# Hymba-style encoder layer in fp32 on 8 cores: memory scores from queries times transposed key weights, one load of the memory, output in three part sums, heavy tiles two by two

### What is the reference?

```python
def hybrid_layer(h, mem, ...):                      # h 1x512x4096, mem 1x256x4096, all f32
    u = rmsnorm(h, pre_g)
    q_att, k_att, v_att, x_lru, q_mem, z_att, z_lru, z_mem = split(u @ w_in)   # w_in 4096x9216
    y_att = windowed_gqa_sink(rope(q_att), rope(k_att), v_att, sink)   # 16 heads of 128, 4 kv heads, +-128 tokens
    y_lru = rglru(conv4(x_lru), forward) + rglru(conv4(x_lru), backward)  # 1024 wide, over all tokens
    y_mem = memory_cross_attention(q_mem, mem, mem_g, w_mem_kv)
    y = concat(rmsnorm(y_att) * silu(z_att), rmsnorm(y_lru) * silu(z_lru), rmsnorm(y_mem) * silu(z_mem))
    return h + rmsnorm(y @ w_out, post_g)           # w_out 4096x4096

def memory_cross_attention(q, mem, mem_g, w_mem_kv):  # 4 heads of 256, 256 memory tokens, w_mem_kv 4096x2048
    km, vm = split(rmsnorm(mem, mem_g) @ w_mem_kv)
    p = softmax(q @ km.T * 256 ** -0.5)
    return p @ vm
```

### What does the change do?

Memory keys are no heavy units any more: own queries (64 rows, 4 heads) times the transposed key weights give rows of 4096, in 16 jobs of 4 light units each; these rows are transposed, scaled by the memory's gain, and multiplied with the memory, which now is loaded once, in f32. The same tiles of the memory, transposed on TensorE, give the rows for the values. The output projection is done in three part sums (recurrent, memory, attention), and the parts are added on VectorE. Heavy units come two by two, with 6, 14, 10 and 10 light ones behind each pair; heavy and light units have rings of their own (3 slots, and 8 slots for light ones, 20 late). The first three light blocks change halves from unit to unit. In the last part of the work two output units are one load of 512 KB. The output gains are applied by channel when rows are packed, and are no longer loaded as 128x16x128.

```diff
-    for h, per in ((H_LRU, 3), (H_LRU + 1, 4), (H_K, 3), (H_V, 2), (H_MEM, 1)):
-        lights = first if h == H_LRU else [next(later) for _ in range(per * KT)]
...
-            order.append(("H", h, k))
-            upto = per * (k + 1) - (held if k < KT - 1 else 0)
-            while used < upto:
-                order.append(("L",) + lights[used])
-                used += 1
...
+PER_LRU1, PER_KV = 7, 5
+def order_of_units():
+    def whole(jobs):
+        return [("L", j, n) for j in jobs for n in range(job_units(j))]
+    first = [("L", j, k) for k in range(KT) for j in range(3)]
+    values = [("L", j, k) for k in range(KT) for j in (J_MV, J_MV + 1)]
+    lights = iter(first + whole(range(3, J_MV)) + values + whole(range(J_OL2, J_END)))
+    for h, per in ((H_LRU, 3), (H_LRU + 1, PER_LRU1), (H_K, PER_KV), (H_V, PER_KV)):
+        for k in range(0, KT, 2):
+            order += [("H", h, k), ("H", h, k + 1)]
+            order += [next(lights) for _ in range(2 * per)]
+    return order + list(lights)
...
+LOAD_AHEAD, SPLIT_AHEAD = (7, 4), 4
+LOADS = sorted(range(N), key=lambda u: u - (LOAD_AHEAD[HEAVY_INDEX[u] % 2] + 0.5 if u in HEAVY_INDEX else 0))
+HR, LR, LR_MORE = 3, 8, 12
...
-                half = k % 2 * OWN
-                return pe.matmul(bank[half:half + OWN, :], rows, w, start=(k < 2), stop=(k >= KT - 2))
+                if j < J_MK:
+                    half = (i + (j if j < 3 else 0)) % 2 * OWN
+                    return pe.matmul(bank[half:half + OWN, :], own_f[:, i, :], w, start=(i < 2), stop=(i >= KT - 2))
+                if j < J_OL:
+                    dt, e = i // 2, i % 2
+                    head = 2 * ((j - J_MK) % 2) + e
+                    return pe.matmul(bank[e * OWN:(e + 1) * OWN, :], qmT[:, head, dt, :], w, start=(dt == 0), stop=(dt == 1))
...
+                _, _, count, part = out_job(j)
+                if i % 8 == 0:
+                    pe.wait_ge(y_packed, (1, 2, 3)[part] + i // 8)
+                y = (y_pk_l, y_pk_m, y_pk_a)[part]
+                return pe.matmul(bank[half:half + OWN, :], y[:, i, :], w, start=(i < 2), stop=(i >= count - 2))
...
+                for m, e in enumerate(MK_AT):
+                    if i == e + 3:
+                        for c in range(4):
+                            tr = pe.transpose(S[1][:, c * P:(c + 1) * P], mk_rows[:, m % 2, c * P:(c + 1) * P], ident[:, :])
+                    if i == e + 5:
+                        for c in range(4):
+                            mm = pe.matmul(S[0][:, pair * N_MEM:(pair + 1) * N_MEM], mk_T[:, m % 2, c, :],
+                                           m_raw[:, 4 * cb + c, :], start=(m == 0 and c == 0), ...)
+                for r, s in enumerate(RV_AT):
+                    if i == s - RV_LEAD:
+                        for kk in range(2):
+                            for t in range(2):
+                                tr = pe.transpose(S[1][:, c * P:(c + 1) * P], m_raw[:, 2 * r + kk, t * P:(t + 1) * P], ident[:, :])
+                    if i == s - RV_LEAD + 2:
+                        for kk in range(2):
+                            for t in range(2):
+                                mm = pe.matmul(o, mrow[:, r % 2, 2 * kk + t, :], pmT[:, t, :, :], ...)
-                    for t in range(2):
-                        pe.matmul(o, mrow_hi[:, slot, t, c], pm_hi[:, t, :, :], start=(t == 0), stop=False)
-                        pe.matmul(o, mrow_hi[:, slot, t, c], pm_lo[:, t, :, :], start=False, stop=False)
-                        mm = pe.matmul(o, mrow_lo[:, slot, t, c], pm_hi[:, t, :, :], start=False, stop=(t == 1))
...
+                if more:
+                    dve.tensor_tensor(light_rows(j), light_rows(j), l_sum[:, :, :], ALU.add).then_inc(light_out, 1)
```

More of the change, by code:

```diff
@@ L59, with out_job, job_units @@
 W_Q, W_K, W_V, W_LRU, W_QMEM, W_Z, W_BLOCKS = 0, 4, 5, 6, 8, 10, 18
[L61 to L68, removed]
+H_LRU, H_K, H_V, H_END = 0, 2, 3, 4
+X_COL = [W_QMEM, W_QMEM + 1, W_Q, W_Q + 1, W_Q + 2, W_Q + 3, W_Z + 4, W_Z + 5, W_Z + 6, W_Z + 7,
+         W_Z, W_Z + 1, W_Z + 2, W_Z + 3]
+J_QM, J_Q, J_ZL, J_ZM, J_ZA, J_MK = 0, 2, 6, 8, 10, 14
+OL_FIRST = 4
+J_OL, J_MV, J_OL2, J_OM, J_OA, J_END = 30, 34, 36, 40, 48, 56
+MK_JOBS = J_OL - J_MK
+def out_job(j):
+    if j < J_MV:
+        return j - J_OL, 16, 8, 0
+    if j < J_OM:
+        return OL_FIRST + j - J_OL2, 16, 8, 0
+    if j < J_OA:
+        return j - J_OM, 24, 8, 1
+    return j - J_OA, 0, 16, 2
+def job_units(j):
+    if j < J_MK:
+        return KT
+    if j < J_OL:
+        return 4
+    if J_MV <= j < J_OL2:
+        return KT
+    return out_job(j)[2]
+WIDTHS = dict(pre=KT, memg=KT, gain=KT, convw=32, convb=8, ba=16, bx=16, lam=16, sink=HP, start=16, end=8,
+              startrot=8, cos=ROT, sin=ROT)
 AT = {}
@@ L150, with hymba @@
 DECAY_AT = 10
[L151 to L181, removed]
+LRU_AT = [B_AT + 5 + 18 * t for t in range(4)] + [C_AT + 3 + 14 * t for t in range(4)]
+YLRU_AT = C_AT + 62
+MQ_AT = C_AT + 64
+GATE_LRU_AT = C_AT + 66
+ZLRU_AT = MQ_AT + 1
+M_LOAD_AT = [C_AT + 3 + 3 * q for q in range(8)]
+M_SQ_AT = C_AT + 60
+M_RMS_AT = C_AT + 79
+MK_AT = [job_end(J_MK + m) // 2 for m in range(MK_JOBS)]
+SOFT_AT = MK_AT[-1] + 8
+assert MK_AT[0] + 2 > M_RMS_AT
+R_RING = 8
+RV_AT = [UNIT_OF["L", J_MV, 2 * r] // 2 for r in range(PAIRS)]
+RV_LEAD = 6
+assert RV_AT[0] - RV_LEAD >= SOFT_AT + 4
+ZMEM_AT = C_AT + 100
+GATE_MEM_AT = job_end(J_MV + 1) // 2 + LAG + 1
+KROPE_AT = V_AT + 8
+QTURN_AT = max(D_AT, GATE_MEM_AT + 12)
+VTURN_AT = QTURN_AT + 2
+ATT_AT = [QTURN_AT + 3 + j for j in range(HP)]
+ZATT_AT = QTURN_AT + 4
+GATE_ATT_AT = ATT_AT[-1] + 7
+FIN_AT = D_AT + 20
+def hymba(nc, xT, memT, params, rope_kc, rope_ks, w_in, w_mk, w_mv, w_out, lru_w, band, ident_c, pairsum_c, x_own,
+          post_c, out):
     ctx = ExitStack()
@@ L217, in hymba @@
[L217 to L239, removed]
+        SLOT = KT * 2 * OWN * 4
+        x_at, x3_at, r_at = base, base + KEY_SLOTS * SLOT, base + CORES * SLOT
@@ new lines, in hymba @@
+        x_hl = Region(x_at, r_at)("x_hl", [P, CORES, KT, 2, OWN], F32R)
+        R = Region(r_at, top)
+        raw_h_at = R.now
+        raw_h = R("raw_h", [P, HR, BW])
+        w_lo = Region(raw_h_at, R.now)("w_lo", [P, HR, BW], F32R)
+        w_hi = R("w_hi", [P, HR, BW], F32R)
+        raw_l = R("raw_l", [P, LR, BW])
+        own_at = R.now
+        own_f = R("own_f", [P, KT, OWN])
+        o_pk = Region(own_at, R.now)("o_pk", [P, HEADS, P])
+        par = R("par", [P, N_PAR])
+        ones = R("ones", [P, P])
@@ L286, in hymba @@
         l_n = R("l_n", [P, 2, SEQ])
-        x_sq = at(lru_at, "x_sq", [P, 2, SEQ])
-        x_acc = at(used["x_sq"], "x_acc", [P, SEQ])
-        own_sq = at(used["x_acc"], "own_sq", [P, 2, OWN])
-        xo_pk = at(xc_at, "xo_pk", [P, HEADS, P])
-        post_pk = at(used["xo_pk"], "post_pk", [P, HEADS, P])
-        assert used["post_pk"] <= R.now
+        t_end = R.now
+        T = Region(t_at, lru_at)
+        x_raw = T("x_raw", [P, 2, 2, SEQ])
+        T = Region(lru_at, t_end)
+        x_sq = T("x_sq", [P, 2, SEQ])
+        x_acc = T("x_acc", [P, SEQ])
+        own_sq = T("own_sq", [P, 2, OWN])
+        rope_t = T("rope_t", [P, HP, ROT])
+        T = Region(t_at, t_end)
+        kT = T("kT", [P, KV_HEADS, KEYS])
+        rot = T("rot", [ROT, 2, KEYS])
+        rope_c = T("rope_c", [ROT, KEYS])
+        rope_s = T("rope_s", [ROT, KEYS])
+        mask = T("mask", [P, KEYS])
+        m_rstd_bc = T("m_rstd_bc", [P, N_MEM])
+        mp = T("mp", [P, 2, N_MEM])
+        pmT = T("pmT", [P, 2, 2, P])
+        mrow = T("mrow", [P, 2, 4, P])
+        y_pk_l = T("y_pk_l", [P, LRU_TILES, OWN])
+        y_pk_m = T("y_pk_m", [P, 8, OWN])
+        T = Region(x3_at, r_at)
+        m_raw = T("m_raw", [P, KT, N_MEM])
+        rows_za = T("rows_za", [P, HP, P])
+        y_rows_l = T("y_rows_l", [P, 4, P])
+        y_rows_m = T("y_rows_m", [P, 4, P])
+        mk_at = T.now
+        mk_rows = T("mk_rows", [P, 2, BW])
+        mk_T = T("mk_T", [P, 2, 4, P])
+        rv = Region(mk_at, T.now)("rv", [P, R_RING, N_MEM])
+        T = Region(mk_at, T.now)
+        m_sq = T("m_sq", [P, 2, N_MEM])
+        m_acc = T("m_acc", [P, N_MEM])
+        T = Region(x_at, x3_at)
+        raw_more = T("raw_more", [P, LR_MORE, BW])
+        vT = T("vT", [P, KV_HEADS, KEYS])
+        v_rows = T("v_rows", [P, 3, BW])
+        qT = T("qT", [P, HP, P])
+        probs = T("probs", [P, 4, KEYS])
+        pT = T("pT", [P, 12, P])
+        y_rows_a = T("y_rows_a", [P, HP, P])
+        y_pk_a = T("y_pk_a", [P, HEADS, OWN])
+        zt_a = T("zt_a", [P, HP, P])
+        l_sum = T("l_sum", [P, 2, P])
+        xo_pk = T("xo_pk", [P, HEADS, P])
+        post_pk = T("post_pk", [P, HEADS, P])
         H = [ctx.enter_context(nc.psum_tensor(f"heavy{n}", [P, BW], F32)) for n in range(4)]
@@ L377, in hymba @@
+        fills, landing = {}, []
+        for n in range(len(LIGHT_UNITS)):
+            if n and joined(n - 1):
+                landing.append(landing[n - 1])
```

(199 more changed lines are left out.)

890 lines of the change are left out of this document (335 added, 555 removed).

### What does the profiler show before the change?

The page is one execution under the profiler, slowest core; times in us unless marked ns, Lnnn a source line. Parts: engine busy times, 40 slices in busy tenths (PEclk is TensorE's granted clock), DMA queues, the critical chain, the costliest instruction groups (busy, mean ns, idle before and its releaser), DMA issues.

```text
span 1050.6 us, 12127 instructions; the slowest of 8 cores (1045.2 to 1050.6 us)
## 1 busy us (share of the span) xinstructions
PE 1006.4 (96%) x4404; PEld 534.6 (51%) x4404; DVE 317.8 (30%) x537; ACT 343.3 (33%) x616; POOL 168.6 (16%) x166
## 2 busy tenths in 40 slices
PE   7999999999999999999998999999899999999996
PEld 4555555455555555555665666666554465222221
DVE  3442235233333334434322495431222000000001
ACT  4433442433432244344323575432312232001000
POOL 2222220102122021121003360100000320000000
PEclk9999999999999999999999999999989999999998
DMA  8998887788897899988899966569899999999996
GB/s 258 271 274 270 269 251 208 216 251 246 243 274 220 239 244 257 266 225 261 250 282 308 297 198 182 153 200 275 286 294 298 317 320 315 311 314 314 314 315 226
DMA packets 148954, 276.07 MB, mean 263 GB/s; under 512 B 16224, under 2 KB 20896, under 8 KB 148512
## 3 DMA queue, kind: packets, MB, share of 16 engines
q1 hardware_dynamic: 148752, 275.17, 87.8%
q10 hardware_dynamic: 144, 0.13, 0.1%
HBM read 274.19 MB, written 1.05 MB: 262 GB/s over the span
## 4 chain that ended last, share of the span: by engine, by line
PE 73%; DMA 22%; DVE 2%; ACT 1%; issue 1%; SPq 0%; DVEq 0%; ACTq 0%
PE light L504 22%; PE heavy L544 14%; PE heavy L545 11%; PE heavy L546 11%; DMA w_raw<-w_out 10%; DMA w_raw<-w_in 5%; DMA w_raw<-w_mem 5%; PE heavy L504 3%; PE side L587 3%; PE side L504 2%; PE side L492 2%; DMA raw_more<-w_out 2%; DVE w_lo L999 1%; PE heavy L697 1%; ACT w_hi L744 1%
## 5 line engine op out<-in xcount | busy, mean ns | idle before, releaser
L999 DVE TENSOR_TENSOR w_lo<-w_raw,w_hi 128x512 fp32r<-128x512 f32 x192 | 149.8, 783 | 440.8 <-ACT w_hi L744 440.4
L744 ACT CAST w_hi<-w_raw 128x512 fp32r<-128x512 f32 x192 | 118.3, 619 | 443.5 <-DMA w_raw<-w_in 337.7
L504 PE MATMUL light<-w_raw,own_f 128*64 128x512 f32 x832 | 257.3, 616 | 0.4 <-DVEq L1073 0.4
L544 PE MATMUL heavy<-x_hl,w_hi 128*128 128x512 f32 (+1 forms) x512 | 197.3, 385 | 20.3 <-DVE w_lo L999 17.0
L545 PE MATMUL heavy<-x_hl,w_hi 128*128 128x512 f32 (+1 forms) x512 | 181.8, 355 | 0.0
L546 PE MATMUL heavy<-x_hl,w_lo 128*128 128x512 f32 (+1 forms) x512 | 180.6, 353 | 0.0
L544 PEld LDWEIGHTS heavy<-x_hl,w_hi 128*128 128x128 f32 x512 | 96.8, 189 | 129.3 <-issue 77.4
L546 PEld LDWEIGHTS heavy<-x_hl,w_lo 128*128 128x128 f32 x512 | 97.3, 190 | 11.7
L545 PEld LDWEIGHTS heavy<-x_hl,w_hi 128*128 128x128 f32 x512 | 97.4, 190 | 9.8 <-issue 1.7
L504 PEld LDWEIGHTS light<-w_raw,own_f 128*64 128x64 f32 x832 | 55.2, 136 | 87.6 <-issue 80.3
L544 PE MATMUL heavy<-m_hl,w_hi 128*128 128x256 f32 x256 | 79.8, 312 | 4.1 <-DVE w_lo L999 4.0
(11 more groups left out here) (211 smaller groups left out, 895.0 us busy)
## 6 DMA issues: line engine op xcount, KB each, us to landing
w_raw<-w_in SPq DMA_DIRECT2D x576, 256.0 KB, 4.8
w_raw<-w_out SPq DMA_DIRECT2D x146, 256.0 KB, 11.5
raw_more<-w_out SPq DMA_DIRECT2D x110, 256.0 KB, 11.5
w_raw<-w_mem SPq DMA_DIRECT2D x98, 256.0 KB, 7.2
x_raw<-xT SPq DMA_DIRECT2D x15, 512.0 KB, 6.1
raw_more<-w_mem SPq DMA_DIRECT2D x30, 256.0 KB, 12.1
m_raw<-memT SPq DMA_DIRECT2D x8, 512.0 KB, 8.0
mrow<-mem_rows SPq DMA_DIRECT2D x8, 512.0 KB, 10.3
```

Of the source, the lines that this page charges most:

```text
L504: return pe.matmul(bank[half:half + OWN, :], rows, w, start=(k < 2), stop=(k >= KT - 2))
L544: pe.matmul(acc, wh[:, c], u_hi, start=start and n % per == 0, stop=False, **check)
L744: act.copy(hi_of(u), raw_of(u)).then_inc(hi_ready, 1)
L999: dve.tensor_tensor(lo_of(u), raw_of(u), f32(hi_of(u)), ALU.subtract).then_inc(lo_ready, 1)
```

### How fast was the old version?

| | |
|---|---|
| time of the profiled execution | 1052.45 us |
| its span, slowest core | 1050.6 us (cores 1045.2 to 1050.6) |
| granted TensorE clock, mean of the cores | 0.989 to 0.994 |
| busy: TensorE matmul, VectorE, ScalarE, GpSimd | 1006.4, 317.8, 343.3, 168.6 us |
| DMA | 276.07 MB, mean 263 GB/s |
| chain of waits | TensorE 73%, DMA 22%, VectorE 2% |
| fp32r matmuls on memory keys (m_hl) | 79.8 + 72.8 + 72.6 us in 768 records |

### What did the forecast say?

TensorE was taken to pace heavy units and DMA at 315 GB/s the output (floor 860 us for 271 MB); block terms 147 + 225 + 170 + 205 + 159 + 12 gave 918 us, stated as 922, between 892 and 965.

### Did it help?

Run time went up by 0.6%.

The changed kernel takes 1056.74 us (median of 20 runs) against 1050.19 us before (median of 20): a ratio of 1.006, 95% interval 1.0039 to 1.008. In some executions of every kernel the cores of one die had a lower granted clock and took some per cent longer; the medians are of all 20, the ratios and the times of the experiments are of the others. The profiled execution took 1051.05 us, span 1049.3 us on its slowest core; its lines are of that core. The profiled execution of the kernel before took 1052.45 us, so the 6.5 us between the medians aren't in the traces: what they show is why nothing was gained. The work did shrink: DMA moved 270.77 MB (276.07 before), ScalarE was busy for 293.3 us (343.3), and there are 3936 matmul records (4404). The mean DMA rate fell all the same, from 263 to 258 GB/s.

The account below looks back on a forecast made before the run.

Parts of the forecast that it names:

- The step that failed: In blocks with heavy units, TensorE's time and the loads' time were compared, as in the second block: 13.3 against 13.3 or 14.7 us.
- 13.3 to 14.7 forecast: Second block, 16 units: 13.3 us on TensorE, 13.3 us of DMA at 315 GB/s, or 14.7 at 284.
- The rival that gave 1056 us: Transfers stall 1.1 us at 64 pairs, memory steps stop TensorE 2 us in 32: 134 us back; slower had 0.02.
- the 205 us forecast: Values: 133 us of TensorE for units, 45 for scores (part in the keys' block), 45 for value rows.
- the sum (918 us): All blocks and ends: 147 + 225 + 170 + 205 + 159 + 12 us.
- output with the ends: Last 192 units at 315 GB/s take 159 us, attention's waits hidden behind 20 slots; ends 12 us.
- The term: Keys' block: 12 units per pair, 160 to 177 us, put at 170 us.
- A limit of 284 GB/s for transfers beside heavy matmuls: Mixed heavy and light stretches: 241 GB/s over a share of 0.85 suggests 284 GB/s, so 14.7 us per 16 units.
- the second block's term: Second recurrent block: 16 units need 13.3 us, or 14.7 at 284 GB/s, about 225 us in all.
- The first block's saving: First block: 4.85 us per k before; paired heavy units and alternating halves give about 8.6 us per two k.
- the 8.6 forecast: First block: two k take about 2 x 2.9 + 3 x 0.93 = 8.6 us, near what ten 256 KB loads need.

### Why was the prediction wrong?

The forecast was 922 us and faster; the changed kernel took 1056.7 us and was 0.6% slower.

**The main cause: the rings of weight slots are shorter than the bursts that the new order makes.** Behind each pair of heavy units stand 6, 14, 10 or 10 light ones, and there are 8 light and 3 heavy slots. During a pair, TensorE frees no light slot (a slot is the room in SBUF for one unit of 256 KB of weights); once the ring is full the transfers stop (2 GB/s from 205 to 210 us), and afterwards TensorE drains eight units in 3.65 us and waits for loads. Changing the slots alone showed it: with 6, 8 and 12 light slots the second block took 312, 276 and 221 us and the kernel about 1130, 1057 and 999 us (the last with the copy of the own tokens and one part sum left out, work that isn't in that block; another run with the same parts left out but 10 light and 4 heavy slots had 261 us in that block, in line with the rest). The first block is held up by the heavy slots instead: with 4 in place of 3 it took 145 us (182 with 3 and the same parts left out), and with the pair's second heavy load two places later in the order 155, against 174. With heavy units one by one, their loads spaced to match and everything else of the change kept, the kernel took 1026.4 us, 2.1% less than before: the pairs, with rings of this size, cost 30 us, more than the 24 us that the rest of the change brought.

**The step that failed** was to take, for every pair of heavy units, the larger of TensorE's time and the loads' time. That is right only if the buffers carry loads through the whole of the heavy work. Counting 14 units of a burst against 8 slots would have shown it: six of them can be loaded only once the burst has begun, and need 5 us at 317 GB/s (an estimate from their 1.57 MB), while TensorE is through with the eight at hand in 3.65 us. The second block's pairs took 17.3 us on the mean (276.5 / 16), and 13.8 with 12 slots, against 13.3 to 14.7 forecast.

**The rival that gave 1056 us** added 1.1 us of stalled transfers at each of 64 pairs to 2 us of stopped TensorE in each of 32 steps of the memory's work; "slower" had two chances in a hundred. It had the right mechanism in its first half, and its total is right by luck: the recurrent blocks alone lost 87 us against the forecast, 2.7 us for each of their 32 pairs, and the 64 us of the second half weren't there, as the values' block, with 27 of the 32 steps, took the 205 us forecast.

**Block by block**, of the 130 us between the sum (918 us) and the span with its start (1049): first block 36 over (heavy slots), second 51 (light slots), keys 33, values none, output with the ends 10, whose cause wasn't looked for.

**The keys' 33 us are another matter.** 203 us stayed with 8 light slots, with 12, and with 4 heavy and 10 light; 6 light slots (231), or the later load (222), made them longer. The term left three things out. The memory's 4.2 MB are loaded there, all from 457 to 504 us, 13 us at 315 GB/s; the first eleven pairs, 12.3 us each, ran at 295 GB/s with a share of 0.92. The last five took 13.7 us each, and the memory's plain f32 work explains only part of that: five of its steps, 12 us, fall before the end of the block. Before them TensorE waited 6.3 us for split weights (2.7 to 7.6 us on the eight cores): ScalarE makes their high part, and it squares the memory in the same fixed order, waiting each time for GpSimd's sum. The granted clock was 0.91 from 608 to 623 us and 0.85 from 623 to 636 besides. So the limits alternate, and what one has spare in one pair isn't given to the next. The memory's loads in the changed kernel, TensorE's wait from 594 to 663 us, and ScalarE's from 600 to 622:

```profile
L499 SPq DMA_DIRECT2D m_raw<-memT x8: 424/432/516, 457.2 to 504.4; - x8
...
PE heavy L568 <- DVE w_lo L986: 6.3, 2, 4.7
...
ACT m_sq L775 <- POOL m_acc L1331: 13.0, 9, 1.7
```

How much each of the three is worth wasn't measured by a run.

**The values' block was forecast at 205 us and took 205.** TensorE is busy for 202.05 us in it, the DMA share is 0.74, and no larger ring shortened it by more than 6 us: it is bound by TensorE. The forecast was 133 us for the units and 45 us for each half of the memory's work, scores and value rows, with some of the scores in the keys' block. In the timeline, four transposes take 0.53 us and four matmuls of 256 columns 1.83 us (distances between starts), 2.4 us per step of two k tiles and so 38 us for the 16 steps of either half. With 11 steps of the scores the block has 64 us of memory work where the forecast had 72; the 8 us less are made up by what it left out, so the exact 205 is in part luck:

```profile
768.42 1.99 PE L672 MATMUL side<-pmT,mrow 128*128 128x256 f32 x8
770.25 0.60 PE L661 MATMUL side<-ident,m_raw 128*128 128x128 f32 x4
770.78 1.95 PE L542 MATMUL light<-raw_l,rv 128*64 128x256 f32 x16
```

**A limit of 284 GB/s for transfers beside heavy matmuls**, which the forecast read from a rate of 241 GB/s divided by a share of 0.85, doesn't exist: with 12 light slots the second block ran at 306 GB/s with a share of 0.97, and with 4 heavy slots the first ran at 297. It was weighed into the second block's term (225 us, between 213 at 315 GB/s and 235 at 284), which 12 slots met with 221.

**The first block's saving was there, but the heavy slots hid it.** Two light units that write different halves of a PSUM bank take 0.93 us together, and in the new order each finds such a partner. With four heavy slots most of the first block's pairs took 8.4 us, near the 8.6 forecast; with three they take 10 to 12.

The Trainium skill's page "Perfetto Trace Analysis" (Optimization Strategy) says that the same gap repeating for a stretch, on the engine that should be saturated, can mean that SBUF has no room for the next tile. The trace agrees: of the loads' queue, 161.6 us of waiting in the second block fall on light slots, in 103 waits.

### What carries over to other kernels?

When work is regrouped into longer runs of one kind, count the slots that the other kind needs to be carried through a run before any saving is booked: the ring must at least hold what the loads bring in the longest time without a release. Here 7.4 us of heavy work and gate matmuls are 2.8 MB at the 377 GB/s of the 5 us from 215 to 220, 10 to 11 units (an estimate), and a burst is 14 units, against 8 light slots. That is the least a ring needs, and not enough: ten light slots still gave 261 us with a share of 0.79, and twelve 221 us with 0.97. A queue with a fixed order has this question once for each kind of load in it, since the one that waits holds all behind it. A sum of larger-of-two terms is a lower bound; read the transfers' share in stretches as short as one cycle of the order to see if they can reach it.

### What did the runs show of the hardware?

With its slots full and then free again, one core's transfers ran at 377 to 391 GB/s over stretches of 5 us in the recurrent blocks, well above the 317 to 320 GB/s that each of the eight cores of the changed kernel had from 900 to 980 us, in the output, where all load without a pause. Here at 384 GB/s (see 230 to 235 us above), and with 12 light slots:

```profile
205.00:210.00 5.00, 5.00 (x24) 4.10 (x23) 0.17 (x1) 0.00 (x0) 0.00 (x0) 1.00 1.05 391
```

Whether that is because neighbouring cores are then idle wasn't tried; the Trainium skill's page "DMA: Bandwidth & Descriptors" (Bandwidth) gives about 358 GB/s for each core when both cores of an HBM domain stream, and more for one alone, which would fit bursts that don't coincide; with all cores loading, the 317 to 320 GB/s measured here stay below that figure.

Waits can have a second price in the clock. In the changed kernel, the stretch from 230 to 235 us had a granted clock of 0.66, a mean between the levels of 1.2 and 2.4 GHz, while its neighbours had 1.00. TensorE had waited 1.71 us for a load, and the five light units behind the wait took 4.5 us, 0.91 us each, where others take 0.46:

```profile
231.18 4.60 PE L530 MATMUL light<-raw_l,own_f 128*64 128x512 f32 x10 [1.71 <-DMA raw_l<-w_in]
235.71 0.50 PE L568 MATMUL heavy<-x_hl,w_hi 128*128 128x512 f32 x1
```
```profile
230.00:231.00 1.00, 0.00 (x0) 0.00 (x0) 0.00 (x0) 0.00 (x0) 0.00 (x0) 1.00 0.95 344
232.00:233.00 1.00, 1.00 (x4) 0.13 (x2) 0.00 (x0) 0.51 (x1) 0.00 (x0) 0.50 1.04 389
```

Over the second block the mean granted clock on the eight cores was 0.99 to 1.00 with 12 light slots, 0.98 to 1.00 with 8 and 0.93 to 0.98 with 6.
